# Summing the turned-back terms of a state space layer before the output matrices

**Trace summary.** How to read it: one execution, slowest core, us unless ns; L and a number is a source line. 1 busy time by engine, 2 the same in 40 slices (tenths; PEclk the granted TensorE clock), 3 DMA queues, 4 the chain that set the end, 5 groups by cost and what they waited for, 6 DMA issues and landing times.

```text
span 1756.2 us, 34533 instructions
## 1 busy us (share of the span) xinstructions
PE 1676.4 (95%) x14491; PEld 1591.7 (91%) x14491; DVE 1236.2 (70%) x1575; ACT 849.1 (48%) x974; POOL 121.5 (7%) x109
## 2 busy tenths in 40 slices
PE   6999999998999998899999999999999999989997
PEld 6989999998999985699999998999998778889997
DVE  5857777786887768857777785777776676664454
ACT  5455545646545441345545645555554644344343
POOL 1002000003600043100000000200000000000000
PEclk9999999999999999999999999999999999999999
DMA  7904555545454532454555690545452122145552
GB/s 287 346 26 168 186 176 187 194 143 192 148 187 167 183 129 98 145 193 144 181 179 184 235 358 28 187 172 191 169 190 96 51 93 97 49 144 186 175 189 73
DMA packets 40061, 286.67 MB, mean 163 GB/s; under 512 B 4576, under 2 KB 4576, under 8 KB 5664
## 3 DMA queue, kind: packets, MB, share of 16 engines
q1 hardware_dynamic: 39024, 280.99, 44.9%
q10 hardware_dynamic: 944, 4.33, 0.7%
HBM read 284.25 MB, written 1.05 MB: 162 GB/s over the span
## 4 chain that ended last, share of the span: by engine, by line
PE 62%; DVE 18%; ACT 10%; issue 8%; POOL 1%; DVEq 0%; DMA 0%; ACTq 0%; POOLq 0%; SPq 0%
PE PS L1867 17%; PE PS L1869 17%; PE PS L1868 17%; ACT whi L404 6%; DVE wlo L979 6%; DVE AR L1205 5%; ACT AR L517 2%; PE PS L2144 1%; PE PS L1881 1%; PE PS L2122 1%; PE PS L2158 1%; DVE AR L1191 1%; PE PS L2523 1%; PE PS L2482 1%; PE PS L2285 0%
## 5 line engine op out<-in xcount | busy, mean ns | idle before, releaser
L1867 PE MATMUL PS<-XH,whi 128*128 128x256 f32 (+1 forms) x2824 | 821.8, 291 | 23.6 <-DVE wlo L979 14.3
L1868 PE MATMUL PS<-XL,whi 128*128 128x256 f32 (+1 forms) x2824 | 811.4, 287 | 0.0
L1869 PE MATMUL PS<-XH,wlo 128*128 128x256 f32 (+1 forms) x2824 | 811.3, 287 | 0.0
L979 DVE TENSOR_TENSOR wlo<-raw,whi 128x2048 fp32r<-128x2048 f32 x240 | 554.5, 2314 | 179.2 <-ACT whi L404 179.1
L1867 PEld LDWEIGHTS PS<-XH,whi 128*128 128x128 f32 x2824 | 543.7, 193 | 37.7 <-issue 19.4
L1868 PEld LDWEIGHTS PS<-XL,whi 128*128 128x128 f32 x2824 | 544.1, 193 | 4.7 <-issue 0.2
L1869 PEld LDWEIGHTS PS<-XH,wlo 128*128 128x128 f32 x2824 | 543.6, 192 | 4.2
L404 ACT ACTIVATE whi<-raw 128x2048 fp32r<-128x2048 f32 x240 | 455.6, 1902 | 55.8 <-PE PS L1869 44.8
L1867 PE MATMUL PS<-HH,whi 128*128 128x256 f32 x756 | 215.3, 285 | 6.5 <-DVE wlo L979 4.7
L1868 PE MATMUL PS<-HL,whi 128*128 128x256 f32 x756 | 214.4, 284 | 0.0
L1869 PE MATMUL PS<-HH,wlo 128*128 128x256 f32 x756 | 214.3, 283 | 0.0
(11 more groups left out here) (389 smaller groups left out, 1509.9 us busy)
## 6 DMA issues: line engine op xcount, KB each, us to landing
raw<-wst SPq DMA_DIRECT2D x248, 1024.0 KB, 4.8
AR<-mst SPq DMA_DIRECT2D x17, 1024.0 KB, 7.0
XT<-x_in SPq DMA_DIRECT2D x2, 512.0 KB, 6.0
AR<-crow ACTq DMA_DIRECT2D x2, 512.0 KB, 5.8
AR<-sbc ACTq DMA_DIRECT2D x1, 1024.0 KB, 6.2
AR<-ctxin ACTq DMA_DIRECT2D x1, 1024.0 KB, 5.7
y_out<-XT SPq DMA_DIRECT2D x1, 1024.0 KB, 3.9
AR<-sgw ACTq DMA_DIRECT2D x1, 512.0 KB, 3.6
```

The source lines that it names most:

```text
L979: dve.tensor_tensor(wlo[:, r, :], raw[:, u % RING, :], whi[:, r, :].bitcast(F32), ALU.subtract)\
L1867: pe.matmul(dst, sh, mh, start=first, stop=False, **kw)
L1868: pe.matmul(dst, sh, ml, start=False, stop=False, **kw)
L1869: return pe.matmul(dst, sl, mh, start=False, stop=last, **kw)
```

**Starting point.**

| | before |
|---|---|
| time, median of three runs | 1759.85 us |
| the profiled execution's own time | 1758.01 us |
| its span in the profile | 1756.2 us |
| busy over the span: TensorE, VectorE, ScalarE, GpSimd | 1676.4, 1236.2, 849.1, 121.5 us |
| busy from 674 to 740 us, the eight steps without the start of the first: TensorE, VectorE, GpSimd | 54.65, 60.77, 18.18 us |
| output matmuls (line 2523) in that stretch, 1024 records of 512 matmuls | 16.4 us |

**Task.**

```python
bu_re = jnp.einsum('gph,blgh->blgp', bbar_re, ug)
bu_im = jnp.einsum('gph,blgh->blgp', bbar_im, ug)
...
_, _, xr, xi = lax.associative_scan(_complex_affine_combine, (a_re, a_im, bu_re, bu_im), axis=1)
y = (jnp.einsum('ghp,blgp->blgh', c_re.astype(jnp.float32), xr)
     - jnp.einsum('ghp,blgp->blgh', c_im.astype(jnp.float32), xi))
y = y.reshape(B, L, D_MODEL) + d_skip.astype(jnp.float32) * u
```

**Change tried.** The two parts of each state are added before the output matrices: on GpSimd, in place, in steps 0 to 6, and on VectorE in step 7. The output matrices then run over two operands in place of four.

```diff
@@ VectorE, scans(s)
                     if s == 7:
                         dve.wait_ge(S["rot_ready"], 8)
                         dve.tensor_tensor(wk[1], wk[1], ts, ALU.mult)
-                        dve.tensor_tensor(wk[3], wk[3], tc, ALU.mult).then_inc(S["x5_last"], 1)
+                        link(dve.tensor_tensor(wk[3], wk[3], tc, ALU.mult))
+                        dve.tensor_tensor(wk[0], wk[0], wk[2], ALU.add)
+                        dve.tensor_tensor(wk[1], wk[1], wk[3], ALU.add).then_inc(S["x5_last"], 1)
@@ TensorE, outputs(s)
-                    pe.wait_ge(S["rot_ready"], s + 1)
                     if s < 7:
                         pe.wait_ge(S["x5_ready"], s + 1)
...
-                        for i, (cm, cn, x5) in enumerate(((CRE, C2RE, 0), (CRE, C2RE, 2), (CIM, C2IM, 1), (CIM, C2IM, 3))):
+                        for x5, (cm, cn) in enumerate(((CRE, C2RE), (CIM, C2IM))):
...
-                                                   wk[x5][:, 64 * pos:64 * pos + w], start=False, stop=(i == 3), **kw)
+                                                   wk[x5][:, 64 * pos:64 * pos + w], start=False, stop=(x5 == 1), **kw)
@@ GpSimd
                 pool.wait_ge(S["rot_ready"], s + 1)
+                pool.tensor_tensor(wk[0], wk[0], wk[2], ALU.add)
                 pool.tensor_tensor(wk[1], wk[1], ts, ALU.mult)
-                pool.tensor_tensor(wk[3], wk[3], tc, ALU.mult).then_inc(S["x5_ready"], 1)
+                link(pool.tensor_tensor(wk[3], wk[3], tc, ALU.mult))
+                pool.tensor_tensor(wk[1], wk[1], wk[3], ALU.add).then_inc(S["x5_ready"], 1)
```

**After the run.**

| | before | after |
|---|---|---|
| time, median | 1760.4 us (4 runs, 1758.01 to 1761.15) | 1771.51 us (4 runs, 1770.64 to 1772.33) |
| span of the profiled execution | 1756.2 us | 1768.8 us |

The account below looks back on a forecast made before the run. The prediction took VectorE to bound the eight steps: 16.4 us of blockings by GpSimd plus 1.3 us in the last step, less 4.2 us of saved waits, made 13.5 us more, 1773.4 us, between 1765 and 1778 us 8 times in 10.

Parts of the forecast that it names:

- VectorE sets the pace of the eight steps: In the eight state-space steps: VectorE's instruction chain is the limit, waiting only 4.2 us in all for TensorE's output matrices.
- VectorE's 4.2 us of waits for them: VectorE's waits for output matrices to give a work buffer back: 4.2 us taken as saved, all there is to win.
- the halved matmuls take about 1 us a step in place of 1.9: TensorE's output matmuls in each step: halved, from 1.9 us to about 1 us, so work buffers come back earlier.
- GpSimd's first two instructions cost VectorE nothing: In each step: GpSimd's existing two instructions of 1.27 us run beside VectorE's PSUM products, and neither side is stretched.
- the two new ones fall on the add, the subtract and the scans: In each step: GpSimd's two added instructions run beside VectorE instructions reading SBUF alone, where the two engines take turns.
- each of 14 blockings: VectorE beside GpSimd's added instructions: 14 blockings of 1.27 x 0.92 us, 16.4 us lost; price taken from another stage.
- the last step's two adds and link on VectorE: Last step, ahead of the split the next stage waits for: two adds of 0.6 us and a link, 1.3 us lost.
- TensorE's later outputs stay within the longer step: TensorE's output matrices, started later, still fit within VectorE's longer step; no cost in the sum.
- The sum: Whole kernel: 16.4 + 1.3 - 4.2 = 13.5 us more, 1773.4 us; slower given 0.84.
- The other side: Adds and scans not held up: gain 4.2 - 1.3 = 2.9 us, ending at 1757 us; within 0.2% given 0.10.

**Why the prediction was right, and where it was off.**

The main cause of the measured outcome: GpSimd's two added instructions a step fall on VectorE's instructions that read SBUF alone, and the two engines take turns there. VectorE's add, subtract and first scan took 14.7 us longer over the eight steps. This was shown by adding GpSimd instructions alone: with two adds of no use on GpSimd in each of seven steps, behind its signal to TensorE, and nothing else changed, the kernel took 1768.16 us against 1759.47, and the same three lines grew by 11.0 us.

- **That VectorE sets the pace of the eight steps, and TensorE's halved output matmuls only win VectorE's 4.2 us of waits for them.** Right for the steps: with half the matmuls and none of the adds they were 4.58 us shorter, though half of TensorE's 16.4 us of output matmuls had gone. The prediction took the 4.2 us as saved in the kernel's time, and that was too much: this kernel gained 2.85 us, as TensorE began the next stage at a granted clock of 0.78, where it had been 1.00, and 1.59 us were lost again there. In the changed kernel this loss was 0.54 us; the prediction has no term for it.
- **That the halved matmuls take about 1 us a step in place of 1.9.** Right for half of the steps: in the changed kernel four of the eight batches took 1.10 us and four 1.90 to 1.92 us, at a lower granted clock. It cost VectorE nothing in the steps, as it did not wait for any of them.
- **That GpSimd's first two instructions cost VectorE nothing and the two new ones fall on the add, the subtract and the scans.** Right: the PSUM products kept their 0.68 us, the add grew by 6.4 us in all, the subtract by 7.4 us, the first scan by 0.9 us, the second not at all. That GpSimd's own two were not stretched before doesn't hold in two of the seven steps: there the first took 1.64 and 1.66 us in place of 1.27, as VectorE had begun an SBUF instruction (L993) just ahead. It does so after the change as well.
- **That each of 14 blockings (a VectorE instruction held up by one of GpSimd) costs VectorE 0.92 of a GpSimd instruction, 16.4 us.** The mechanism is right, the size too large. The 14 cost 14.7 us, 1.05 us each, 0.83 of 1.27 us. The price came from an earlier stage, where GpSimd instructions of 2.10 us held two long VectorE subtractions (4.49 us alone, 8.36 us beside them) up for 1.93 us each, 0.17 us less than their length. Here an add that came 0.05 us behind a GpSimd instruction of 1.28 us lost 1.09 us, 0.19 us less, and one that came 0.05 us behind a useless add of 1.04 us lost 0.85 us, also 0.19 us less. So it fits all three lengths that some 0.2 us of a GpSimd instruction is free, whatever its length, which weighs more in a short one; that is worked out from a few rows and not tested. With one GpSimd add a step in place of two, the same price held: 7.4 us for seven.
- **That the last step's two adds and link on VectorE cost 1.3 us ahead of the next stage's first split of weights.** Right: they stand between the last product and that split, 0.6 us each and a link of 0.1 us, and the balance of the steps, 14.7 + 1.3 - 4.2 = 11.8 us against 11.56 us measured, needs them.
- **That TensorE's later outputs stay within the longer step.** Right, and the step that most needed a test, since TensorE waited 17.1 us for GpSimd's last add. In the changed kernel the outputs end 2.0 to 3.9 us before VectorE needs their buffers. With half the matmuls, no adds, and outputs that were made to start 6.4 to 6.9 us behind a step's turns, TensorE waited 12.5 us and the kernel took 1756.78 us; without that delay it took 1756.62 us.
- **The sum, 13.5 us more and 1773.4 us.** The kernel took 1771.51 us, 11.1 us more; the interval of 8.5 to 14.6 us (0.0048 and 0.0083 of 1760.4) holds both. The term that was off most is the price of a blocking, 1.7 us too large; with the 0.54 us lost at the next stage, which the sum left out, the rows give 14.7 + 1.3 - 4.2 + 0.5 = 12.3 us. The 1.2 us from there to the 11.1 us of the medians is within the scatter of single runs of one kernel (1758.01 to 1761.15 us before).
- **The other side, 1757 us without any holding up.** It did not come. With the adds left out the kernel did end there, at 1756.62 us, but by other terms: this kernel lacks the 1.3 us of the last step, and lost 1.59 us at the next stage. That the numbers agree is luck.

The page "SBUF — State Buffer" of the Trainium skill, section "SBUF: two separate sides", says that VectorE and GpSimd share a pair of SBUF ports, and that whichever instruction starts first, a VectorE one with two SBUF inputs or a GpSimd one that reads SBUF, has it to its end while the other is blocked. The trace agrees: GpSimd's third instruction started 0.05 us ahead and kept its 1.28 us, and VectorE's add behind it took 1.78 us in place of 0.69. That is 1.09 us lost, not the 1.23 us that GpSimd still ran, so the rows show a little less than a block to the end. It also agrees that a VectorE product with one input in PSUM, not two in SBUF, kept 0.68 us beside GpSimd.

**What to carry to other kernels.**

Here work on an idle GpSimd was free where VectorE, at that moment, took an input from PSUM (0.68 us either way); beside VectorE instructions with two SBUF inputs it cost VectorE most of its own length (1.05 us of 1.27). So look at the timeline for what lies beside it, not at GpSimd's busy share. A wait of TensorE, even 17 us of it, says nothing of the cost until the wait of the engine that sets the pace has been read. And matmuls saved on an engine with time to spare are worth about the waits for them: 4.58 us of steps here for 4.2 us of waits, and only 2.85 us of the kernel's time.

**What the hardware showed beyond that.**

The first scan takes turns with GpSimd too. In the step where VectorE's add came first (0.12 us ahead of GpSimd's third instruction), everything shifted by one instruction: GpSimd's third took 1.71 us, the subtract 1.74 us, and GpSimd's fourth fell on the scan, which took 2.17 us in place of 1.22 (timeline of after):

```profile
687.06 0.70 DVE L1506 TENSOR_TENSOR AR<-AR 128x512 f32<-128x512 f32 x1
687.18 1.71 POOL L2689 TENSOR_TENSOR AR<-AR 128x512 f32<-128x512 f32 x1
687.68 1.74 DVE L1507 TENSOR_TENSOR AR<-AR 128x512 f32<-128x512 f32 x1
688.96 1.59 POOL L2690 TENSOR_TENSOR AR<-AR 128x512 f32<-128x512 f32 x1
689.46 2.17 DVE L1523 TENSOR_TENSOR_SCAN AR<-AR 128x512 f32<-128x512 f32 x1
```

In the changed kernel TensorE's granted clock was lower around its longer waits, and the next stage paid. Three of the seven batches ahead of the last took 1.90 to 1.92 us, behind waits of 4.24 to 4.74 us; the other four took 1.10 us, behind waits of 2.57 us or less, and the last 1.92 us behind 3.00 us. Two of them:

```profile
699.95 1.10 PE L2524 MATMUL PS<-AR 128*32 128x64 f32 x64 [0.22 <-POOL AR L2690]
...
710.34 1.92 PE L2524 MATMUL PS<-AR 128*32 128x64 f32 x64 [4.74 <-POOL AR L2690]
```

The granted clock of its last 11 us of steps was 0.63 and of the next stage's first 8 us 0.87; in the kernel before it was 1.00 in both. Of the two levels, 1.2 and 2.4 GHz, TensorE thus had both in these stretches. With half the matmuls and no adds the next stage lost 1.59 us, about a third of the 4.58 us that the steps had won; in the changed kernel it lost 0.54 us. The timelines of TensorE show the difference: in the changed kernel the full clock is back 1.2 us after the next stage's first matmul (at 750.87 us), when 5 records have run at the lower one, and with half the matmuls and no adds 3.6 us after it (at 735.26 us), when 16 have. First the changed kernel, then the other:

```profile
751.89 0.39 PE L1870 MATMUL PS<-XL,whi 128*128 128x256 f32 x1
752.10 0.30 PE L1871 MATMUL PS<-XH,wlo 128*128 128x256 f32 x1
752.23 0.28 PE L1869 MATMUL PS<-XH,whi 128*128 128x256 f32 x1
```

```profile
738.62 0.41 PE L1867 MATMUL PS<-XH,whi 128*128 128x256 f32 x1
738.84 0.32 PE L1868 MATMUL PS<-XL,whi 128*128 128x256 f32 x1
739.00 0.28 PE L1869 MATMUL PS<-XH,wlo 128*128 128x256 f32 x1
```

At some 0.09 us a record that is about 0.5 and 1.5 us. Ahead of the next stage's first matmul TensorE had waited 0.34 us in the changed kernel and 0.88 us in the other; what brings the clock back sooner in the one is not shown, with one profile of each.
